# Output projection of a two-layer mixture-of-experts backbone: float32 products replaced by three products of rounded halves

## The edit

Each projected tile and each of the two parts of `w_out` is written as a rounded half and a remainder, and the product is formed as three products by `split_product`. ScalarE copies the rounded halves, VectorE subtracts them. The halves of the first part of `w_out` are formed in the gate stage (slices 19 and 20), those of the second part and of the first two tiles behind the gate stage, those of tile n + 2 behind `residual(n)`. The two expert packs that were asked for during the projection now wait for its end like the next two.

```diff
                     if n < 2:
-                        for k in range(3 if half else 2):
-                            pe.wait_ge(wout_in[k], 16 * (L + 1))
+                        pe.wait_ge(wo_lower, 3 * L + (3 if half else 1))
                     elif half == 0:
                         pe.wait_ge(slot_taken_v, before(L) + n - 1)
-                    for k in range(KD):
-                        w = wout_last[:, k, :] if half else wout_first[k // 6][:, k % 6, :]
-                        last = pe.matmul(s[:, half * 512:(half + 1) * 512], mT[:, k, t * P:(t + 1) * P], w,
-                                         start=(k == 0), stop=(k == KD - 1))
+                    pe.wait_ge(mt_lower, before(L) + n + 1)
+                    last = split_product(s[:, half * 512:(half + 1) * 512], [
+                        (mT_hi[n % 2][:, k, :], mT_low[:, k, t * P:(t + 1) * P], *wo_halves(half, k)) for k in range(KD)])
                     if half:
                         close(last, sgroups)
+                        mark["projected", L, n] = st["g"]
...
+                def wo_low(part, count):
+                    dve.wait_ge(wo_upper, 3 * L + count)
+                    for raw_w, hi, lo in part:
+                        last = dve.tensor_tensor(lo, raw_w, hi.bitcast(F32), ALU.subtract)
+                    last.then_inc(wo_lower, 1)
+                def mt_low(n):
+                    t = qt[n]
+                    dve.wait_ge(mt_upper, before(L) + n + 1)
+                    dve.tensor_tensor(mT_low[:, :, t * P:(t + 1) * P], mT[:, :, t * P:(t + 1) * P],
+                                      mT_hi[n % 2].bitcast(F32), ALU.subtract).then_inc(mt_lower, 1)
...
+                    if u == 20:
+                        wo_low(wo_first, 1)
...
+                for n in range(2):
+                    mt_low(n)
+                for k in range(2):
+                    wo_low(wo_last[k:k + 1], 2 + k)
...
                     residual(n)
+                    if n + 2 < nq:
+                        mt_low(n + 2)
                     if 0 < n < last:
                         modulated(n - 1)
...
+                    if u == 19:
+                        for k in range(2):
+                            act.wait_ge(wout_in[k], 16 * (L + 1))
+                        wo_up(wo_first)
...
+                act.wait_ge(pool_sum, PS(L + 1))
+                for n in range(2):
+                    mt_up(n)
+                act.wait_ge(wout_in[2], 16 * (L + 1))
+                for k in range(2):
+                    wo_up(wo_last[k:k + 1])
+                mt_up(2)
                 last = len(qt) - 1
                 for n in range(last - 1):
+                    if n + 3 <= last:
+                        mt_up(n + 3)
                     if n >= 2:
                         router_rows(n - 2)
                     store_rows(n)
...
-                for n in range(2):
-                    load_pack(n)
                 sp.wait_ge(groups_done, mark["wout_used", L])
-                for n in range(2, 4):
+                for n in range(4):
                     load_pack(n)
                 load(5, 0)
```

More of the change, by code:

```diff
@@ L347, in program, with wo_halves @@
         mT = ar3(68, KD, TOK)
+        mT_low, mT_hi = rd3(68, KD, TOK), [rd3(48, KD, P), rd3(52, KD, P)]
+        wo_first = [(wout_first[0], rd3(56, 6, 512), rd3(155, 6, 512)),
+                    (wout_first[1][:, 0:1, :], rd3(167, 1, 512), rd3(149, 1, 512)),
+                    (wout_first[1][:, 1:2, :], rd3(153, 1, 512), rd3(151, 1, 512))]
+        wo_last = [(wout_last[:, k:k + 4, :], w_low[0][:, k:k + 4, :], w_low[1][:, k:k + 4, :]) for k in (0, 4)]
+        def wo_halves(half, k):
+            first = 4 * (k // 4) if half else (0 if k < 6 else k)
+            _, hi, lo = wo_last[k // 4] if half else wo_first[max(0, k - 5)]
+            return hi[:, k - first, :], lo[:, k - first, :]
         oT = [oT_mla, ofT, oT_nat]
@@ L437, in program @@
         slots_zero = sem("slots_zero")
+        wo_upper, wo_lower = sem("wo_upper"), sem("wo_lower")
+        mt_upper, mt_lower = sem("mt_upper"), sem("mt_lower")
         bars = {e: sem(f"phase_{e}") for e in ("pe", "dve", "act", "pool", "sp")}
@@ L2188, in _, with wo_up, mt_up @@
                 out_upper(0, 3)
+                def wo_up(part):
+                    for raw_w, hi, lo in part:
+                        last = act.copy(hi, raw_w)
+                    last.then_inc(wo_upper, 1)
+                def mt_up(n):
+                    t = qt[n]
+                    if n >= 2:
+                        act.wait_ge(groups_done, mark["projected", L, n - 2])
+                    act.copy(mT_hi[n % 2], mT[:, :, t * P:(t + 1) * P]).then_inc(mt_upper, 1)
                 n = 0
```

## What the kernel has to compute

```python
def merge_branches(o_mla, o_fnet, o_nat, g_lin, w_o_mla, w_o_fnet, w_o_nat, w_out, b_out):
    g = jax.nn.sigmoid(g_lin.astype(jnp.float32)).astype(o_mla.dtype)
    g_mla, g_fnet, g_nat = jnp.split(g, N_BRANCHES, axis=-1)
    m = g_mla * (o_mla @ w_o_mla) + g_fnet * (o_fnet @ w_o_fnet) + g_nat * (o_nat @ w_o_nat)
    return m @ w_out + b_out
...
        x = layer_norm(alpha * x + g_a * y_lat, ln1_g[l], ln1_b[l])
        h_f = modulate(x, sh_f, sc_f).reshape(b * s, d)
        ...
        f_all = hier_moe(jnp.concatenate([h_fc, h_f], axis=0), w_rg[l], b_rg[l], w_re[l], b_re[l], w_gate_e[l], w_up_e[l], w_down_e[l])
```

## The kernel as it stood

| what | value |
| --- | --- |
| time, median of 3 runs | 2711.09 us (2709.33 to 2712.0) |
| time of the profiled execution | 2714.97 us |
| its span | 2713.1 us |
| busy share: PE, PEld, DVE, ACT, POOL | 91%, 56%, 34%, 23%, 13% |
| chain that ended last, by engine | PE 68%, DMA 15%, DVE 10%, ACT 3%, issue 2% |
| highest rate of a fortieth of the span | 427 GB/s |
| line L1061 (projection), matmul records and busy time | 320, 141.8 us |

### Profiler output for the unedited kernel

The page is one execution under the profiler, slowest core; times in us unless marked ns, Lnnn a source line. Parts: engine busy times, 40 slices in busy tenths (PEclk is TensorE's granted clock), DMA queues, the critical chain, the costliest instruction groups (busy, mean ns, idle before and its releaser), DMA issues.

```text
span 2713.1 us, 32510 instructions
## 1 busy us (share of the span) xinstructions
PE 2467.9 (91%) x12669; PEld 1517.5 (56%) x12669; DVE 923.3 (34%) x1794; ACT 624.7 (23%) x1170; POOL 346.9 (13%) x401
## 2 busy tenths in 40 slices
PE   5999899999999888989995999899999898989884
PEld 3768556788885533434332768567886433434331
DVE  3345566622224720001004534556331820001003
ACT  2331345622220111111012422446331010111100
POOL 1241000001111220000002530000011220000001
PEclk7999999999999999999998999999999989999997
DMA  9571001322217599999996560004333789999994
GB/s 287 192 259 47 7 1 13 84 64 61 70 43 229 223 370 425 427 424 419 427 424 224 185 219 32 7 5 97 96 93 144 285 356 425 427 422 407 426 419 148
DMA packets 219896, 604.35 MB, mean 223 GB/s; under 512 B 65280, under 2 KB 141456, under 8 KB 186592
## 3 DMA queue, kind: packets, MB, share of 16 engines
q1 hardware_dynamic: 192354, 528.64, 51.5%
q0 software_dynamic: 24512, 63.13, 6.6%
q10 hardware_dynamic: 2880, 10.49, 1.0%
HBM read 585.70 MB, written 38.16 MB: 230 GB/s over the span
## 4 chain that ended last, share of the span: by engine, by line
PE 68%; DMA 15%; DVE 10%; ACT 3%; issue 2%; SPq 1%; POOL 1%; DVEq 0%; ACTq 0%; POOLq 0%
PE slot L1164 22%; PE abank L726 18%; PE vbank L726 10%; DMA arena<-in_w_down_e 6%; DMA arena<-in_w_up_e 5%; PE slot L1061 3%; PE vbank L937 2%; DVE nmx L1586 1%; DMA arena<-in_w_in 1%; DVE stat L1299 1%; PE vbank L884 1%; PE slot L964 1%; PE vbank L718 1%; ACT arena L2120 1%; PE abank L820 1%
## 5 line engine op out<-in xcount | busy, mean ns | idle before, releaser
L1164 PE MATMUL slot<-arena 128*64 128x512 f32 (+2 forms) x3264 | 829.2, 618 | 81.1 <-DMA arena<-in_w_up_e 48.6
L1164 PEld LDWEIGHTS slot<-arena 128*64 128x64 f32 (+2 forms) x3264 | 299.3, 147 | 557.6 <-issue 545.6
L726 PE MATMUL abank<-round,round 128*128 128x512 f32 (+1 forms) x1792 | 492.6, 355 | 7.4 <-DVE round L1396 4.2
L726 PEld LDWEIGHTS abank<-round,round 128*128 128x128 f32 x1792 | 318.4, 189 | 70.9 <-issue 13.3
L1937 DVE TENSOR_TENSOR arena<-slot,arena 128x512 f32<-128x512 f32 x76 | 52.6, 692 | 789.9 <-ACT arena L2254 506.5
L726 PE MATMUL abank<-hT_low,round 128*128 128x512 f32 (+1 forms) x896 | 317.9, 355 | 0.0
L726 PE MATMUL vbank<-round,round 128*128 128x512 f32 (+3 forms) x1248 | 291.9, 363 | 4.2 <-issue 3.1
L726 PEld LDWEIGHTS vbank<-round,round 128*128 128x128 f32 x1248 | 216.8, 190 | 38.7 <-issue 5.6
L726 PEld LDWEIGHTS abank<-hT_low,round 128*128 128x128 f32 x896 | 168.8, 188 | 23.9 <-issue 0.5
L1678 DVE TENSOR_TENSOR arena<-vbank,arena 128x512 f32<-128x512 f32 x72 | 43.4, 603 | 304.4 <-PE vbank L726 304.1
L1061 PE MATMUL slot<-arena 128*128 128x512 f32 x320 | 141.8, 605 | 3.4 <-POOL arena L2408 3.4
(11 more groups left out here) (302 smaller groups left out, 2712.5 us busy)
## 6 DMA issues: line engine op xcount, KB each, us to landing
arena<-in_w_up_e SPq DMA_DIRECT2D x44, 2048.0 KB, 19.2
arena<-in_w_down_e SPq DMA_DIRECT2D x44, 2048.0 KB, 23.7
arena<-in_w_gate_e SPq DMA_DIRECT2D x40, 2048.0 KB, 27.0
arena<-in_w_gate_e SPq DMA_DIRECT2D x48, 1024.0 KB, 19.2
arena<-in_w_ada POOLq DMA_DIRECT2D x80, 512.0 KB, 5.0
arena<-in_w_up_e SPq DMA_DIRECT2D x40, 1024.0 KB, 10.8
arena<-in_w_down_e SPq DMA_DIRECT2D x40, 1024.0 KB, 30.3
arena<-in_w_in SPq DMA_DIRECT2D x48, 512.0 KB, 4.2
```

Source lines behind the costliest of these rows:

```text
L726: last = pe.matmul(to, x, y, start=(k == 0 and q == 0), stop=(k == len(terms) - 1 and q == 2))
L1164: last = pe.matmul(to[at, cols], x[:, at], w[:, at_w, :], start=first, stop=final)
```

## Timing with the edit

Change in run time: +0.24%.

| | before | after |
| --- | --- | --- |
| median, 19 runs each | 2709.33 us | 2715.45 us |
| ratio, 95% interval | | 1.0024 [1.0016, 1.0033] |
| profiled execution, its span | 2714.97, 2713.1 us | 2716.22, 2714.4 us |

The change is slower by 0.24%, about 6.5 us.

A forecast was written before the change was run, and what follows sets the result against it. TensorE bounds only the projection's head, VectorE the rest; layer 0 ends some 2 us earlier, layer 1 about level, and the earlier projection end pays for the packs. Sum: about 1 us less, 2710 us predicted, range 2699 to 2723.

The forecast's parts named there:

- gain of 2 us at the head: Projection head, each layer: three faster half tiles save 4.1 us, less a new copy (1.0 us) and subtraction (about 1.25 us).
- VectorE's new subtractions: Behind the first residual: 1.25 us per tile, 5 us in layer 0 (tiles 2 to 5), 2.5 us in layer 1.
- lower clock near the end: Last projection tiles: a TensorE that idles more may run them at the lower clock, 1 or 2 us a layer.
- VectorE bounds the tiles: Projection from the first residual on: VectorE is the bound, waiting some 5 us for tiles in layer 0, none in layer 1.
- the condition that the forecast of the head had set: Projection head: about 2 us gained in each layer only if the halves of the second weight part are there in time.
- the projection ends earlier (about 14 us in layer 0, 6 us in layer 1), which pays for the two packs given up: Projection end: the earlier end was to offset two packs no longer loaded early, 4.2 MB, 10 us at 427 GB/s.
- The price of the loads: Expert loads moved behind the projection: two packs, 4.2 MB, priced at 10 us at 427 GB/s.
- the strongest way to a slower time: Projection end: packs starting together delay the last rows' store and gather, 5 us a layer, 2721 us; slower overall: 0.29.

## Looking back

### Why the prediction was wrong

The forecast was 2710 us and no change. The kernel became 0.24% slower (ratio 1.0024, interval 1.0016 to 1.0033), and the main cause is the two expert loads of 2 MB each that no longer run during the projection of a layer: moved alone, with every product left as it was, they make the kernel before 1.0042 times as long [1.0028, 1.0057], about 11 us; left out of the changed kernel, they take its time back to 0.9997 of the kernel before [0.9983, 1.0011]. The traces show where: counted from the end of the gate stage, the last expert load of layer 0 landed 4.3 us later than before (604.0 us in place of 599.7 us), and 2.3 us earlier than before with the two loads left out; in layer 1 the changed kernel lost nothing (560.0 us in place of 561.7 us). These are single executions: for the same code of layer 1 two of them differ by 1.2 us (560.0 and 561.2 us).

- **Right in the total, not in its terms: the rounded projection is about neutral.** The prediction weighed a gain of 2 us at the head against VectorE's new subtractions and a lower clock near the end; layer 0 was to end 2 us earlier and layer 1 level. With the two loads out of the way the rest of the change measured 0.9997 of the kernel before. But in the changed kernel the store of the last rows was issued 1.8 us later in layer 0 and 1.4 us later in layer 1, counted from the gate stage, so that the agreement of the total is in part luck.
- **Right: VectorE bounds the tiles.** From the first residual to the router product behind the last normalisation layer 0 took 80.8 us (849.44 to 930.23 us) and 81.3 us before (848.08 to 929.41), so the subtractions did eat the waits; in layer 1, without waits to win, it took 49.4 us and 47.4 us before, 2.0 us more where 2.5 us were forecast.
- **Right: the lower clock near the end.** From that product to the issue of the last store it took 5.8 us in place of 4.5 us in layer 0, and 7.4 us in place of 5.8 us in layer 1. The granted clock between 930 and 940 us was 0.75, and 1.00 before, and between 2156 and 2164 us 0.57, and 0.71 before. That is 1.3 and 1.5 us, where 1 or 2 us a layer were forecast.
- **Wrong in part: the head of layer 0.** Three half tiles were to take 16.6 us and took 19.44 us. TensorE had stood still for 3.75 us, and the granted clock from 826 to 840 us was 0.76. So the first residual came 22.0 us behind the gate stage in place of 21.0 us, where a gain of 2 us was forecast. In layer 1 the gain was there: 20.5 us in place of 22.7 us. The head is not the main cost: with four idle products put on TensorE, so that it did not stand still there, the first residual of layer 0 came 2.0 us earlier and that of layer 1 0.9 us later, and the kernel took 1.0025 of the kernel before [1.0011, 1.0038], no better than without. In that run the third half tile waited for the halves of the second weight part: the condition that the forecast of the head had set, that these are there in time, did not hold.
- **The step that failed: "the projection ends earlier (about 14 us in layer 0, 6 us in layer 1), which pays for the two packs given up".** The loads wait until TensorE has projected the last tile. In layer 1 that came 7.9 us earlier (49.1 us behind the gate stage in place of 57.0 us), and there the loads were paid for; in layer 0 it came only 2.4 us earlier (89.4 us in place of 91.8 us), and there they were not. The forecast of 14 us is about what twelve half tiles at 1.4 us each give, less the new head, as if TensorE alone set the pace, although the prediction itself had VectorE bound everything behind the first residual. The faster TensorE ran into the order of ScalarE's queue: it reached the turn of tile 0 4.3 us earlier, and then stood 6.13 us (0.72 us before) for copies that sit behind a store, which waits for VectorE. With these copies put ahead of the store the loads started 4.1 us earlier and the kernel measured 1.0010 [0.9999, 1.0022]; that leans to 3 to 4 us won back, but the interval overlaps with that of the changed kernel. No run shows what an end 14 us earlier would have paid. The estimate took the speed of one engine through a stretch in which three engines wait on each other in fixed orders.
- **The price of the loads was seen, and not set too low.** The prediction priced them at 10 us of transfer a layer and paid them off with the earlier start; moved alone they cost about 11 us over both layers, so the price was, if anything, too high, and it was the payment that failed. The case that they delay the last rows' store and gather, by 5 us a layer, was named as the strongest way to a slower time, at 2721 us. The kernel before with the loads alone took 2721.09 us; the changed kernel took 2715.45 us. The store half of that case did not happen: the last store of layer 0 took 11.14 us and 11.25 us before, that of layer 1 11.49 us and 15.09 us before. The gather did take longer: 9.81 us and 6.96 us before in layer 0, 5.83 us and 3.24 us before in layer 1. From the issue of the store to the landing of the gather that made 2.8 us more in layer 0 and 1.0 us less in layer 1.

The Trainium skill, page "DMA: Bandwidth & Descriptors", section "Queues, rings and completion order", says that a DMA engine goes round between the queues that have work, a packet at a time. The store of layer 0, issued from another engine's queue than the loads, agrees with that: 11.14 us with more loads in flight and 11.25 us before. By that rule a transfer on a queue of its own shares the engines and does not stand behind all that was asked for earlier.

By the middle values rounding did pay a part of the loads: 1.0042 with the loads late and float32 products, 1.0024 with the loads late and rounded products, about 5 us. The two intervals overlap (1.0028 to 1.0057 and 1.0016 to 1.0033), so this is not certain. It is not settled either how the price divides between the gathers that take longer and the loads that arrive later behind them: with only one of the two packs late the kernel took 1.0013 [1.0003, 1.0022], between what a free stretch that fills up and what a price per byte would give.

### What to carry to other kernels

When a change frees an engine but takes the buffer of an early load, price the load by the stretch that it moves into: here the queues were 87% busy there already, and 4.2 MB a layer cost 11 us over two layers, while 24.6 us less of matmul time, most of it in tiles that VectorE paces, earned nothing that could be measured. Before an event is forecast to come earlier because one engine is faster, follow the program order of every engine that the event waits for; a copy that sits behind a waiting store holds back a matmul stream. Look at what the next stage waits for first: here it was bytes, not products.

### What the runs showed of the hardware that was not expected

A pause of TensorE of 3.75 us at the head of the projection was followed by a granted clock of 0.76 over the next stretch (826 to 840 us), a mean of its two levels of 1.2 and 2.4 GHz, and three half tiles took 19.44 us, where 72 products at 0.229 us would take an estimated 16.6 us; in layer 1, after a pause of 4.55 us, they took 17.93 us. With more loads in flight the gather of 128 rows took 9.81 us in layer 0, and 6.96 us before, while the store of the last rows took 11.14 us and 11.25 us. In layer 1 the gather went from 3.24 to 5.83 us and the store from 15.09 to 11.49 us; the runs do not show why that store became shorter.
